# Diagonal tap stacks built in SBUF by GpSimd, and the gate's layer norm split between ScalarE and an affine step on the spatial product

**Trace summary.** One profiled execution on the slowest core, in us unless ns is written; L12 is line 12 of the kernel. 1 busy time (PEld: TensorE's weight loads), 2 busy tenths in 40 slices (PEclk: granted clock), 3 DMA queues, 4 the chain that ended last, 5 costly groups with the idle time before them and its releaser, 6 DMA issues.

```text
span 5604.6 us, 91104 instructions; the slowest of 8 cores (5568.9 to 5604.6 us)
## 1 busy us (share of the span) xinstructions
PE 4316.9 (77%) x31392; PEld 2672.7 (48%) x31392; DVE 2389.9 (43%) x4036; ACT 1490.5 (27%) x2782; POOL 768.2 (14%) x1184
## 2 busy tenths in 40 slices
PE   3555667677888788987888678886798777997787
PEld 2434545333446566632436457632445546753343
DVE  2412415424465153643455234551636335462445
ACT  2323445213222142213122132221322122221322
POOL 3200112001111021201112021200121011210110
PEclk8877889888999889998999889998899888998898
DMA  6665577454343624445344643447244453445442
GB/s 202 241 181 163 179 282 273 143 142 134 127 135 120 159 63 148 135 135 144 112 145 137 129 111 104 130 129 169 92 155 132 115 124 95 140 142 137 127 125 94
DMA packets 348337, 805.57 MB, mean 144 GB/s; under 512 B 88816, under 2 KB 174192, under 8 KB 332144
## 3 DMA queue, kind: packets, MB, share of 16 engines
q1 hardware_dynamic: 330608, 736.82, 45.1%
q10 hardware_dynamic: 17280, 62.92, 2.7%
HBM read 692.70 MB, written 106.90 MB: 143 GB/s over the span
## 4 chain that ended last, share of the span: by engine, by line
PE 49%; DVE 16%; DMA 13%; ACT 7%; issue 7%; SPq 5%; POOL 2%; ACTq 0%; DVEq 0%; POOLq 0%
PE ps L246 36%; DMA stg<-wst 6%; DMA wdt<-dgq 6%; PE ps L526 3%; PE ps L258 3%; SPq L508 2%; PE ps L679 2%; ACT slots L215 2%; DVE rs L294 2%; DVE sA L375 2%; PE ps L310 2%; DVE sB L380 2%; DVE sA L384 2%; SPq L511 1%; DVE dbuf L400 1%
## 5 line engine op out<-in xcount | busy, mean ns | idle before, releaser
L246 PE MATMUL ps<-h,slots 128*128 128x272 bf16 (+1 forms) x13056 | 2064.7, 319 | 250.6 <-ACT seqb L365 90.3
L246 PEld LDWEIGHTS ps<-h,slots 128*128 128x128 bf16 x13056 | 1291.0, 100 | 999.2 <-issue 323.5
L246 PE MATMUL ps<-ym,slots 128*128 128x272 bf16 (+1 forms) x5376 | 809.3, 313 | 2.2 <-DVE x L318 2.2
L246 PEld LDWEIGHTS ps<-ym,slots 128*128 128x128 bf16 x5376 | 526.2, 98 | 279.5 <-issue 3.0
L526 PE MATMUL ps<-ym,wdt 128*32 128x276 bf16 (+2 forms) x6144 | 343.2, 388 | 362.0 <-DMA wdt<-dgq 361.5
L526 PEld LDWEIGHTS ps<-ym,wdt 128*32 128x32 bf16 x6144 | 203.2, 116 | 485.7 <-issue 436.8
L365 ACT ACTIVATE seqb<-ps 128x272 f32<-128x272 f32 (+3 forms) x512 | 172.4, 391 | 766.4 <-PE ps L246 239.4
L633 POOL TENSOR_TENSOR ym<-big,t 128x512 bf16<-128x512 f32 x192 | 206.3, 1099 | 1236.5 <-ACT big L625 1233.7
L369 POOL COPY pool_hp<-seqb 128x15 f32<-128x15 f32 x256 | 152.2, 594 | 1458.3 <-ACT seqb L365 1458.3
L679 PE MATMUL ps<-slots,h 128*128 128x256 bf16 (+1 forms) x2304 | 279.5, 287 | 91.8 <-DVE h L296 91.8
L469 DVE TENSOR_TENSOR agb<-ps,t 128x272 bf16<-128x272 f32 (+3 forms) x256 | 99.0, 429 | 582.6 <-ACT t L456 582.6
(11 more groups left out here) (92 smaller groups left out, 3755.9 us busy)
## 6 DMA issues: line engine op xcount, KB each, us to landing
slots<-wq SPq DMA_DIRECT2D x840, 512.0 KB, 3.7
stg<-wst SPq DMA_DIRECT2D x120, 1024.0 KB, 7.9
ym<-asc SPq DMA_DIRECT2D x512, 129.8 KB, 3.9
wq<-slots ACTq DMA_DIRECT2D x120, 512.0 KB, 7.6
wdt<-dgq SPq DMA_DIRECT2D x128, 256.0 KB, 4.9
asc<-agb SPq DMA_DIRECT2D x128, 128.0 KB, 2.7
yT<-big SPq DMA_DIRECT2D x64, 256.0 KB, 2.3
x<-xT SPq DMA_DIRECT2D x32, 256.0 KB, 6.0
```

Source lines behind the costliest of these rows:

```text
L246: inst = e.matmul(psap(tile, bi, n), lhsT=lhs_fn(k), rhs=rhs_fn(k, c0, n), start=(k == 0), stop=(k == nk - 1))
```

**Starting point.**

| | before |
|---|---|
| time, median of 3 runs | 5573.23 us (5571.89 to 5597.72) |
| profiled execution: time, span of its slowest core | 5606.45 us, 5604.6 us |
| PE (matmul) busy | 4316.9 us, 77% |
| VectorE (DVE) busy | 2389.9 us, 43% |
| ScalarE (ACT) busy | 1490.5 us, 27% |
| GpSimd (POOL) busy | 768.2 us, 14% |
| chain that ended last | PE 49%, DVE 16%, DMA 13% (stg<-wst 6%, wdt<-dgq 6%), ACT 7%, issue 7%, SyncE queue 5% |
| moved by DMA | 805.57 MB, 144 GB/s mean; wdt<-dgq 128 loads of 256 KB |

**Task.**

```python
def layernorm(x, g, b):
    mu = jnp.mean(xf, axis=-1, keepdims=True)
    var = jnp.mean(jnp.square(xf - mu), axis=-1, keepdims=True)
    y = (xf - mu) * lax.rsqrt(var + LN_EPS) * g + b
...
def conv_mixer(a, hist, w, b, ng, nb):      # causal depthwise convolution, width 31
    h = jnp.concatenate([hist, a], axis=1)
    y = lax.conv_general_dilated(h, w[:, None, :], window_strides=(1,), padding='VALID',
                                 feature_group_count=D_INNER) + b
    y = jax.nn.silu(layernorm(y, ng, nb))
...
def sgu_mixer(u, v, ws, bs, ng, nb):        # chunks of L = 128 tokens, 4 heads of 512 channels
    vn = layernorm(v, ng, nb)
    wm = jnp.where(mask[None], wl, jnp.zeros_like(wl))      # lower triangular (H, L, L)
    vc = vn.reshape(B, n, L, SGU_HEADS, SGU_HEAD_DIM)
    s = jnp.einsum('hij,bnjhc->bnihc', wm, vc) + jnp.transpose(bs[:, :L])[:, :, None]
    y = u * s.reshape(B, T, E)
    return y, vn[:, -L:]                                    # the normalised rows are an output too
```

**Change tried.** The diagonal stacks are no longer stored in DRAM: GpSimd builds the stack of tile `ct` in every group straight into one of three `wdt` buffers, one step earlier in program order than the load stood. In the gating layer ScalarE normalises the rows in one activation (scale 1/std, bias -mean/std) without weight and shift. These go to the eviction of the spatial product, where channels lie on partitions: product times weight of the channel, plus a table `bt` (channel shift times row sum of the spatial matrix, plus spatial bias), made once in the first group. Three of the four heads are evicted so by VectorE; the fourth by ScalarE (four activations), with the table added by GpSimd. Where the normalised rows are an output, ScalarE writes them in float32 as well; weight and shift are applied to these on VectorE in the last group only, the sample rows kept in DRAM (`svn`) until then. The order of the two row buffers is turned in groups with four chunks.

```diff
@@ -142,7 +146,7 @@
     pso = sb("pso", [128, 2, 240], F32)
     cso = sb("cso", [128, 480], F32)
     seqb = sb("seqb", [128, 2, SEQW], F32)
-    wdt = sb("wdt", [128, 2, 1024], BF16)
+    wdt = sb("wdt", [128, NWD, 1024], BF16)
     sA = sb("sA", [128, SEQW], F32)
     sB = sb("sB", [128, SEQW], F32)
     dbuf = sb("dbuf", [128, 4, 544], BF16)
@@ -157,11 +161,13 @@
     ash = [ym2d[:, q * 2720:q * 2720 + 4 * ASW].rearrange("p (g t) -> p g t", g=4) for q in range(NASH)]
     ASHK = [[("ym", c) for c in range(5 * q, 5 * q + 5)] for q in range(NASH)]
     stg2d = stg[:, :, :].rearrange("p a b -> p (a b)")
-    dgs = vraw[:, :].bitcast(BF16)
     vrawB = ym2d[:, 0:4096].bitcast(F32)
     vnbB = ym2d[:, 4096:6144]
     assert tuple(vrawB.shape) == (128, 2048), vrawB.shape
-    mv = sb("mv", [128, 2, 4], F32)
+    mv = sb("mv", [128, 2, 5], F32)
+    bt = sb("bt", [128, 16, 128], F32)
+    ones_1 = sb("ones_1", [128, 128], BF16)
+    x2d = x[:, :, :].rearrange("p a b -> p (a b)")
 
     state = {"tile": 0, "loaded": 0, "par": 0, "fine": 0}
 
@@ -318,17 +324,6 @@
             blockwise("dve", G, lambda e, bi, c0, n, m=m, tile=tile: e.tensor_tensor(
                 out=XAP(G, m, c0, n), in0=psap(tile, bi, n), in1=XAP(G, m, c0, n), op=ALU.add),
                 reads=[*PK(tile), XK(G, m)], writes=[XK(G, m)])
-
-    def gen_dg(ct):
-        hf = ct % 2
-        wc = par[:, P_CONVW + ct * 32:P_CONVW + ct * 32 + 32]
-        S.add("pool", lambda e, hf=hf, wc=wc: e.tensor_tensor(
-            out=dgs[:, hf * 1024:(hf + 1) * 1024].rearrange("p (a b) -> p a b", b=32),
-            in0=wc.unsqueeze(2).broadcast_to([128, 32, 32]),
-            in1=bc[:, B_IDENT:B_IDENT + 32].unsqueeze(1).broadcast_to([128, 32, 32]), op=ALU.mult),
-            reads=[], writes=[("dgs", hf)])
-        S.add("sp", lambda e, ct=ct, hf=hf: [e.dma_start(out=dgq[ct], in_=dgs[:, hf * 1024:(hf + 1) * 1024])],
-              reads=[("dgs", hf)], writes=[("dgq", ct)], dkey=("dgs", hf))
 
     def pool_layer(G, g, gbase, cbase, j, l, skip_norm=False, pre_out=None):
@@ -402,9 +397,6 @@
                                                       op0=ALU.mult, op1=ALU.subtract)
                     return inst
                 S.add("dve", dfn, reads=[rk, ("seqb", p)], writes=[("d", m)])
-            if g == 0 and l == 0:
-                for m in range(4):
-                    gen_dg(4 * gq + m)
             for m in range(4):
                 ct = 4 * gq + m
                 sl = use_chunk(gbase + cz[m // 2])
@@ -493,10 +485,14 @@
                 return r
             S.add("sp", put, reads=[("agb", q)], writes=[("asc", ct)], dkey=("agb", q), ndma=2 if smp else 1)
 
-        def load_wd(ct):
-            w2 = ct % 2
-            S.add("sp", lambda e, w2=w2, ct=ct: [e.dma_start(out=wdt[:, w2, :], in_=dgq[ct])],
-                  reads=[("dgq", ct)], writes=[("wdt", w2)], dkey=("wdt", w2))
+        def gen_wd(ct):
+            w2 = ct % NWD
+            wc = par[:, P_CONVW + ct * 32:P_CONVW + ct * 32 + 32]
+            S.add("pool", lambda e, w2=w2, wc=wc: e.tensor_tensor(
+                out=wdt[:, w2, :].rearrange("p (a b) -> p a b", b=32),
+                in0=wc.unsqueeze(2).broadcast_to([128, 32, 32]),
+                in1=bc[:, B_IDENT:B_IDENT + 32].unsqueeze(1).broadcast_to([128, 32, 32]), op=ALU.mult),
+                reads=[], writes=[("wdt", w2)])
 
         def spread_get(ct):
             b = ct % NASH
@@ -562,8 +558,8 @@
                 spread_put(st)
             if 0 <= st - 1 < 16:
                 spread_get(st - 1)
-            if 0 <= st - 2 < 16:
-                load_wd(st - 2)
+            if 0 <= st - 1 < 16:
+                gen_wd(st - 1)
             if 0 <= st - 3 < 16:
                 taps(st - 3)
             if 0 <= st - 4 < 16:
@@ -657,7 +653,7 @@
             tok0, nt = tchunks[tci]
             nb = 1
             tl = [next_tile(Gv) for _ in range(4)]
-            bs = tci % 2
+            bs = (tci + 1 + len(tchunks)) % 2
             if bs == 0:
                 VR, VNB = vraw, dbuf2
@@ -702,30 +698,23 @@
                   reads=[("mv", bs)], writes=[("mv2", bs)])
             S.add("dve", lambda e, nt=nt, bs=bs: e.reciprocal(out=mv[0:nt, bs, 3:4], in_=mv[0:nt, bs, 2:3]),
                   reads=[("mv2", bs)], writes=[("mv3", bs)])
-            S.add("dve", lambda e, nt=nt, VR=VR, bs=bs: e.scalar_tensor_tensor(
-                out=VR[0:nt, :], in0=VR[0:nt, :], scalar=mv[0:nt, bs, 0:1], in1=bc[0:nt, B_SGG:B_SGG + 2048],
-                op0=ALU.subtract, op1=ALU.mult),
-                reads=VK + [("mv", bs)], writes=VK)
-            need_f32 = (nt == 32) or (g == ngroups - 1 and tci == 3)
-            if need_f32:
-                S.add("dve", lambda e, nt=nt, VR=VR, bs=bs: e.scalar_tensor_tensor(
-                    out=VR[0:nt, :], in0=VR[0:nt, :], scalar=mv[0:nt, bs, 3:4], in1=bc[0:nt, B_SGB:B_SGB + 2048],
-                    op0=ALU.mult, op1=ALU.add),
-                    reads=VK + [("mv3", bs)], writes=VK)
-                S.add("act", lambda e, nt=nt, VR=VR, VNB=VNB: e.activation(out=VNB[0:nt, 0:2048], in_=VR[0:nt, :], func=AF.Copy),
-                      reads=VK, writes=DK)
-            else:
-                S.add("dve", lambda e, nt=nt, VR=VR, VNB=VNB, bs=bs: e.scalar_tensor_tensor(
-                    out=VNB[0:nt, 0:2048], in0=VR[0:nt, :], scalar=mv[0:nt, bs, 3:4], in1=bc[0:nt, B_SGB:B_SGB + 2048],
-                    op0=ALU.mult, op1=ALU.add),
-                    reads=VK + [("mv3", bs)], writes=DK)
-            if nt == 32:
-                s = G["s"]
-                S.add("sp", lambda e, s=s, VR=VR: [e.dma_start(out=o_sgus[s], in_=VR[0:32, :])],
-                      reads=VK, writes=[("o_sgus", s)], dkey=("vraw", bs))
-            elif g == ngroups - 1 and tci == 3:
-                S.add("sp", lambda e, VR=VR: [e.dma_start(out=o_sgup[:, :], in_=VR[:, :])],
-                      reads=VK, writes=[("o_sgup",)], dkey=("vraw", bs))
+            S.add("dve", lambda e, nt=nt, bs=bs: e.scalar_tensor_tensor(
+                out=mv[0:nt, bs, 4:5], in0=mv[0:nt, bs, 0:1], scalar=-1.0, in1=mv[0:nt, bs, 3:4],
+                op0=ALU.mult, op1=ALU.mult),
+                reads=[("mv", bs), ("mv3", bs)], writes=[("mv4", bs)])
+            S.add("act", lambda e, nt=nt, VR=VR, VNB=VNB, bs=bs: e.activation(
+                out=VNB[0:nt, 0:2048], in_=VR[0:nt, :], func=AF.Identity,
+                bias=mv[0:nt, bs, 4:5], scale=mv[0:nt, bs, 3:4]),
+                reads=VK + [("mv3", bs), ("mv4", bs)], writes=DK)
+            if (nt == 32) or (g == ngroups - 1 and tci == 3):
+                S.add("act", lambda e, nt=nt, VR=VR, bs=bs: e.activation(
+                    out=VR[0:nt, :], in_=VR[0:nt, :], func=AF.Identity,
+                    bias=mv[0:nt, bs, 4:5], scale=mv[0:nt, bs, 3:4]),
+                    reads=VK + [("mv3", bs), ("mv4", bs)], writes=VK)
+                if nt == 32:
+                    s = G["s"]
+                    S.add("sp", lambda e, s=s, VR=VR: [e.dma_start(out=svn[s], in_=VR[0:32, :])],
+                          reads=VK, writes=[("svn",)], dkey=("vraw", bs))
             stg_info[tci] = (tok0, nt, VNB, DK)
 
         def sstage(tci):
@@ -742,13 +731,55 @@
                     return inst
                 S.add("pe", sfn, reads=DK + [("wmT",)], writes=[*PK(tile)])
 
+                BK = [("big", 4 * hd + m) for m in range(4)]
+                if hd == 3:
+                    def sev(e, hd=hd, nt=nt, tok0=tok0, tile=tile):
+                        inst = None
+                        for m in range(4):
+                            inst = e.activation(out=big[:, 4 * hd + m, tok0:tok0 + nt], in_=psap(tile, 0, nt, off=m * 128),
+                                                func=AF.Copy, scale=par[:, P_SGG + 4 * hd + m:P_SGG + 4 * hd + m + 1])
+                        return inst
+                    S.add("act", sev, reads=[*PK(tile)], writes=BK)
+                    S.add("pool", lambda e, hd=hd, nt=nt, tok0=tok0: e.tensor_tensor(
+                        out=big[:, 4 * hd:4 * hd + 4, tok0:tok0 + nt], in0=big[:, 4 * hd:4 * hd + 4, tok0:tok0 + nt],
+                        in1=bt[:, 4 * hd:4 * hd + 4, 0:nt], op=ALU.add),
+                        reads=BK + [("bt",)], writes=BK)
+                    continue
+
                 def sev(e, hd=hd, nt=nt, tok0=tok0, tile=tile):
                     inst = None
                     for m in range(4):
-                        inst = e.tensor_tensor(out=big[:, 4 * hd + m, tok0:tok0 + nt], in0=psap(tile, 0, nt, off=m * 128),
-                                               in1=bc[:, B_BSB + hd * 128:B_BSB + hd * 128 + nt], op=ALU.add)
+                        c = 4 * hd + m
+                        inst = e.scalar_tensor_tensor(out=big[:, c, tok0:tok0 + nt], in0=psap(tile, 0, nt, off=m * 128),
+                                                      scalar=par[:, P_SGG + c:P_SGG + c + 1], in1=bt[:, c, 0:nt],
```

(67 more changed lines are left out.)

**Forecast.** TensorE was taken to bound the kernel, waiting for others in the two changed stages. 5573 - 320 - 60 - 80 + 10 gave near 5120, put at 5150 us for uncovered waits; 8 in 10 between 5070 and 5290.

**After the run.** Change in run time: -6.8%.

The kernel after takes 5207.22 us (5201.89 to 5231.36) against 5585.48 us for the kernel before in the same runs: a ratio of 0.9321, with a 95% interval of 0.9264 to 0.9378, or 378 us less. Executions in which the cores of one die ran at a lower clock than the others are left out of all times here, and where the only profile of a kernel is of such an execution, its stages are read on the undisturbed cores 4 to 7.

A forecast was written before the change was run, and what follows sets the result against it.

The forecast's parts named there:

- TensorE waits on the load because it is issued late: Convolution front: TensorE waits 361.5 us in all, 88 times, for the stack's load, issued one step ahead.
- Some 320 us of waits go: Convolution fronts: 300 to 340 us of TensorE's waits for the stack's load were counted as gone.
- 60 us more: Convolution fronts: tap matmuls after a wait run slower; 0.91 us for most of 88 waits, another 60 us gained.
- In the first group some of the waits fall under its weight stream: First group's convolution front: some of the counted waits fall under the weight stream; no size of its own.
- The build goes to GpSimd, which was idle, at no cost: Convolution front: a GpSimd build of 2.08 us from constants, with three buffers, replaces the load where GpSimd was idle.
- The gating layer gives about 80 us: Gating v stage: waits for evictions and normalisation shrink by about 10 us in each of eight groups, 80 us.
- the late affine step: Last group: two pairs of VectorE passes and two transfers cost perhaps 10 us, mostly under the output projection.
- The strongest way to slower: Stack wait becomes one for rows read back; 36 ScalarE normalisations delay TensorE's evictions: about 5645 us, chance of slower 0.02.

The follow-up runs named there:

- the kernel with the stacks alone: The kernel before with only the GpSimd build of the stacks into three buffers, gating layer unchanged; 0.95 of the kernel before, 5286 us at the lowest.

**Why the prediction was right.**

The forecast was 5150 us, between 5070 and 5290; the kernel took 5207 us, 378 us less than before. The main cause is the one named: in the convolution fronts TensorE stood waiting for a diagonal weight stack that SyncE loaded from DRAM one step ahead. The fronts of groups 1 to 7 fell from 1146 to 854 us. The mechanism was right and one size off: the waits that go were counted too high. Two terms were missing, 65 us gained in the first group and 42 us lost in the pooling layers; that the total came so near is in part luck.

1. *TensorE waits on the load because it is issued late.* Right, and the larger part. With the stacks still loaded, but one step earlier into three buffers, the fronts took 930 us: 217 of the 292 us. The loads themselves were not named as a cost, and 65 to 76 us of the gain come from dropping them: with the load put first in its step as well, the fronts still took 930 us. The wait for the stack was then gone, but TensorE waited 135 us for the rows stored and read back (73.8 and 60.9 us), whose store landed in 5.8 us, instead of 4.1 in the kernel that loads no stacks.

2. *Some 320 us of waits go and 60 us more, because the matmuls behind a wait are slow.* The first of these terms was mis-sized. The fronts gave 299 us in all, group 0 included, not 380. In groups 1 to 7, averaged over the cores, TensorE's waits (those of over 0.15 us) fell by 224 us, from 368 to 144: 303 us for the stack went, but 75 us came for the spread rows, the other operand, and 5 us for others. Before, no wait at the taps had ended with the spread rows, as the stack came later. The rest of these fronts, in which TensorE does not wait, fell by 69 us, near the 60 of the sum, and the clock followed: in one front the granted mean went from 0.84 to 0.92 and the same 792 matmuls were busy 101 us instead of 112.

3. *In the first group some of the waits fall under its weight stream.* Right for the front: 42 us of waits for the stack went there, the matmuls of the channel mean waited 39 us longer for ScalarE, which in this group also converts the weights, and the front fell by 6 us. But the sum had no term for the pooling layer ahead of it, which fell from 293 to 227 us. The stores of the stacks stood in SyncE's queue ahead of weight loads and waited for GpSimd, up to 19.9 us at a time and 95 us in all, so the weight stream stood still. With builds and stores put back into the new kernel that layer took 291 us and the kernel 5268 us; with the builds alone 230 us and 5210 us.

4. *The build goes to GpSimd, which was idle, at no cost.* True inside the front, wrong at its edge, and not seen: the first three builds of a group depend on nothing, so GpSimd runs them at the end of the pooling layer ahead. VectorE additions with both operands in SBUF that start under a build take 2.2 to 2.4 us instead of 0.69 to 0.80, and TensorE waits up to 9.1 us instead of 4.3 for their result. This took back 42 us over groups 1 to 7. With these builds held until the convolution's input is ready, the additions took 0.69 to 0.75 us again, 38 of the 42 us came back, and the kernel took 5178 us, less than any of the four runs of the change as made (5202 to 5231).

5. *The gating layer gives about 80 us, less 10 for the late affine step.* Right in size: 63 us net by stage, 68 us between the ends of the kernel with the stacks alone and the kernel with both parts. VectorE went from 51 to 34 busy us in a v stage of 64, now 56 us. TensorE's waits at the spatial product went from 119 to 55 us; 53 of these are for ScalarE, which now normalises. The v stages and products gave 87 us; the u, z and output projections behind them took 23 back, 5 of it in the last group, where the affine step stands, and 17 in the four even groups. Some 9 us of it are longer waits for weight chunks; the rest was not traced to a cause.

In sum: fronts -299, first group's pooling layer -65, gating -63, given back +42, the rest +2, by stages -384 us (each rounded).

The strongest way to slower named a wait that changes its name to the rows read back. It did so to the extent of 87 us of 361.5 on the slowest core. Why the spread reads come late just there was not tried; the largest wait, 8.5 us, is one for the sample rows.

**What to carry to other kernels.**

When a wait names a transfer, look at where it is issued before replacing it: issuing this one earlier gave three quarters of what removing it gave in the fronts. A store in a queue that is issued in program order holds every load behind it until its producer is done; here 16 such stores cost 60 us, nearly as much as 128 loads of the stacks (65 to 76 us). Work moved to an idle engine starts as soon as its inputs allow; give it a dependency that keeps it away from the critical operations that it slows down.

**What the runs showed of the hardware.**

A GpSimd operation that multiplies two SBUF operands (the build of a stack, 1.9 us for 1024 columns) holds up VectorE operations with two SBUF operands: of the 24 with 512 to 573 columns that started under a build 23 took 2.2 to 2.4 us, against 0.69 to 0.80 us without overlap, those that had started just before a build 0.69 to 0.79 us, and three builds among them took 6.99 us instead of three times 1.9. VectorE evictions from PSUM with one scalar operand did not notice: 0.751 us for 512 columns both in the 52 that overlapped a build and in the 12 that did not. The Trainium skill, "SBUF — State Buffer", section "Who interferes with whom", says that a VectorE instruction with two SBUF inputs contends with a GpSimd instruction that reads SBUF, and calls the shared pair of ports an exclusive lock; this case's traces agree, with the numbers above.
